# An eight-core hybrid decoder layer: the first 1024 tokens in another load order, and the last LayerNorm step shared out anew

## The edit

- The first two cuts are loaded in quarters of 2048 columns. The order of GpSimd's queue becomes: first cut with the two k weights, q weights 0 and 1, second cut, q weights 2 to 7, the two v weights, then the other cuts. The work follows: k and q blocks 0 and 1 of cut 0, the same four blocks of cut 1 quarter by quarter into four banks (`group`), q blocks 2 to 7 of both cuts, then v of both.
- SyncE loads qscale first. The other constants wait for the first v tile (`p_v` 1); the two copies of the caches wait for `a_pv` 8 and go behind the small stores. ScalarE and VectorE begin with a wait for qscale alone; the negations of the sinks move to the first attention unit.
- For tiles 0 to 15 GpSimd adds b, and the store waits for it. For tile 16 ScalarE writes no normalized tile: VectorE does (z - mean) * g and then * rs + b in four column quarters, and each quarter has its own store.

The diff, without the declarations of semaphores:

```diff
@@ -30,10 +30,17 @@
     return 4 * (2 * j + half) + r
 
 
+
+GROUP = [("k", 0, 1), ("k", 1, 1), ("q", 0, 1), ("q", 1, 1)]
+
+
 def work_order():
 
     w = [("setup",)]
-    for n in range(NCUT):
+    w += [("k", 0, 0), ("k", 1, 0), ("q", 0, 0), ("q", 1, 0), ("group",)] + GROUP
+    w += [("q", b, n) for b in range(2, 8) for n in range(2)]
+    w += [("v", t) for n in range(2) for t in TILES_OF[n]]
+    for n in range(2, NCUT):
         w += [("k", j, n) for j in range(2)]
         w += [("v", t) for t in TILES_OF[n]]
         w += [("q", b, n) for b in range(8)]
@@ -73,7 +80,7 @@
                 w += [("lb", prev)]
         w += [("la", t)]
         prev = t
-    w += [("lb", prev)]
+    w += [("last", q) for q in range(4)]
     return w
 
 
@@ -290,7 +298,25 @@
 
             for it in WORK:
                 kind, o_ = it[0], ORD[it]
-                if kind in ("k", "q", "z"):
+                if it in GROUP:
+                    continue
+                if kind == "group":
+                    gb = []
+                    for gi in GROUP:
+                        if gi[0] == "k":
+                            gb.append(take(XB[gi], (a_k, ORD[gi])))
+                        else:
+                            k_, val = QV[gi]
+                            gb.append(take(XB[gi], ((a_q if k_ else v_q), val)))
+                    for quarter in range(4):
+                        e.wait_ge(d_xq[1][quarter], 16)
+                        for gi, b in zip(GROUP, gb):
+                            wv = slot(gi[1]) if gi[0] == "k" else wq[:, gi[1]]
+                            for kc in range(4 * quarter, 4 * quarter + 4):
+                                ins = e.matmul(bank(b), lhsT=wv[:, kc, :], rhs=xcut(1)[:, kc, :], start=kc == 0, stop=kc == 15)
+                            if quarter == 3:
+                                ins.then_inc(p_k if gi[0] == "k" else p_q, 1)
+                elif kind in ("k", "q", "z"):
                     b_, n = it[1:]
                     o, w = CUTS[n]
                     xv = xcut(n)
@@ -311,10 +337,9 @@
                         b = take(XB[it], (v_z1, o_))
                         sig = p_z
                     for kc in range(16):
-                        if kind == "k" and n == 0:
-                            if kc % 4 == 0:
-                                e.wait_ge(d_x[kc // 4 if kc < 4 else NCUT - 1 + kc // 4], 16)
-                        elif kind == "k" and kc == 0:
+                        if kind == "k" and n == 0 and kc % 4 == 0:
+                            e.wait_ge(d_xq[0][kc // 4], 16)
+                        elif kind == "k" and n >= 2 and kc == 0:
                             e.wait_ge(d_x[n], 16)
                         ins = e.matmul(bank(b)[:, 0:w], lhsT=wv[:, kc, :], rhs=xv[:, kc, :], start=kc == 0, stop=kc == 15)
                     ins.then_inc(sig, 1)
@@ -454,7 +479,7 @@
 
 
         def prog_act(e):
-            e.wait_ge(d_const, 16 * 6)
+            e.wait_ge(d_qs, 16)
             for it in WORK:
                 kind, o_ = it[0], ORD[it]
                 if kind == "k":
@@ -551,6 +576,8 @@
                     e.wait_ge(v_nm, o_)
                     e.activation(out=nmr[:, t:t + 1], in_=nmean[:, t:t + 1], func=AF.Identity, bias=0.0, scale=rs[:, t:t + 1]).then_inc(a_nr, 1)
                     e.wait_ge(a_nr, o_)
+                    if t == 16:
+                        continue
                     if t >= 2:
                         e.wait_ge(d_y[t % 2], 16 * (t // 2))
                     for nb in range(2):
@@ -560,9 +587,7 @@
 
 
         def prog_dve(e):
-            e.wait_ge(d_const, 16 * 6)
-            e.tensor_scalar(out=nsnk[:], in0=nsnk[:], scalar1=-1.0, scalar2=None, op0=ALU.mult).then_inc(v_neg, 1)
-            e.tensor_scalar(out=nsnks[:], in0=nsnks[:], scalar1=-1.0, scalar2=None, op0=ALU.mult).then_inc(v_neg, 1)
+            e.wait_ge(d_qs, 16)
             for it in WORK:
                 kind, o_ = it[0], ORD[it]
                 if kind == "k":
@@ -592,8 +617,12 @@
                     u = it[1]
                     t, j, h_ = u
                     k, lo = UN[u] % 2, unit_lo(u)
-                    e.wait_ge(v_neg, 2)
-                    e.wait_ge(d_id, 48)
+                    if o_ == 1:
+                        e.wait_ge(d_const, 16 * 5)
+                        e.tensor_scalar(out=nsnk[:], in0=nsnk[:], scalar1=-1.0, scalar2=None, op0=ALU.mult).then_inc(v_neg, 1)
+                        e.tensor_scalar(out=nsnks[:], in0=nsnks[:], scalar1=-1.0, scalar2=None, op0=ALU.mult).then_inc(v_neg, 1)
+                        e.wait_ge(v_neg, 2)
+                        e.wait_ge(d_id, 48)
                     if o_ > 2:
                         e.wait_ge(v_n, 4 * (o_ - 2))
                     sk = nsnk[:, (2 * j + h_) * 4:(2 * j + h_) * 4 + 4] if t < 16 else nsnks[:, 4 * j:4 * j + 4]
@@ -715,8 +744,25 @@
                     e.wait_ge(d_gb, 32)
                     y8 = yt[t % 2].rearrange("p (k e) -> p k e", k=8)
                     e.tensor_tensor(out=y8, in0=y8, in1=gvec, op=ALU.mult).then_inc(v_lg, 1)
-                    e.wait_ge(v_lg, o_)
-                    e.tensor_tensor(out=yt[t % 2], in0=yt[t % 2], in1=bvec, op=ALU.add).then_inc(v_lb, 1)
+                elif kind == "last":
+
+                    def first(q):
+                        yq = yt[0][:, q * 512:(q + 1) * 512].rearrange("p (k e) -> p k e", k=2)
+                        e.scalar_tensor_tensor(out=yq, in0=pre(16, q).rearrange("p (k e) -> p k e", k=2), scalar=nmean[:, 16:17],
+                                               in1=gvec[:, 2 * q:2 * q + 2, :], op0=ALU.add, op1=ALU.mult).then_inc(v_l1, 1)
+
+                    q = it[1]
+                    if q == 0:
+                        e.wait_ge(v_nm, 17)
+                        e.wait_ge(d_y[0], 16 * 8)
+                        first(0)
+                    if q < 3:
+                        first(q + 1)
+                    e.wait_ge(a_rs, 17)
+                    e.wait_ge(v_l1, q + 1)
+                    yq = yt[0][:, q * 512:(q + 1) * 512]
+                    e.scalar_tensor_tensor(out=yq, in0=yq, scalar=rs[:, 16:17], in1=bvec[:, q * 512:(q + 1) * 512], op0=ALU.mult,
+                                           op1=ALU.add).then_inc(v_l2, 1)
 
 
         def prog_pool(e):
@@ -728,15 +774,27 @@
                 src_ap = w_d[src] if i < R_WO else wo_d[1][:, (i - R_WO) * 2048:(i - R_WO + 1) * 2048]
                 e.dma_start(out=RING[:, i % NRING, :], in_=src_ap).then_inc(d_w[i % NRING], 16)
 
-            e.dma_start(out=XT[:, 0:2048], in_=xt_d[:, 0:2048]).then_inc(d_x[0], 16)
+            def x_quarter(n, q):
+                lo = 16 * CUTS[n][0] + 2048 * q
+                e.dma_start(out=XT[:, lo:lo + 2048], in_=xt_d[:, lo:lo + 2048]).then_inc(d_xq[n][q], 16)
+
+            def q_load(b_):
+                e.dma_start(out=YC[:, b_ * 2048:(b_ + 1) * 2048], in_=w_d[4 + b_]).then_inc(d_q[b_], 16)
+
+            x_quarter(0, 0)
             ring_load(0)
             for q in range(1, 4):
-                e.dma_start(out=XT[:, 2048 * q:2048 * (q + 1)], in_=xt_d[:, 2048 * q:2048 * (q + 1)]).then_inc(d_x[NCUT - 1 + q], 16)
-            for i in range(1, 4):
-                ring_load(i)
-            for b_ in range(8):
-                e.dma_start(out=YC[:, b_ * 2048:(b_ + 1) * 2048], in_=w_d[4 + b_]).then_inc(d_q[b_], 16)
-            for n in range(1, NCUT):
+                x_quarter(0, q)
+            ring_load(1)
+            q_load(0)
+            q_load(1)
+            for q in range(4):
+                x_quarter(1, q)
+            for b_ in range(2, 8):
+                q_load(b_)
+            ring_load(2)
+            ring_load(3)
+            for n in range(2, NCUT):
                 o, w = CUTS[n]
                 e.dma_start(out=XT[:, 16 * o:16 * (o + w)], in_=xt_d[:, 16 * o:16 * (o + w)]).then_inc(d_x[n], 16)
             e.dma_start(out=identb[:], in_=id_d[:, :]).then_inc(d_id, 16)
@@ -759,19 +817,26 @@
             for nb in range(2, 4):
                 e.dma_start(out=XT[:, nb * 8192:(nb + 1) * 8192], in_=wo_d[nb]).then_inc(d_wo[nb], 16)
 
+            e.wait_ge(d_gb, 32)
+            for t in range(16):
+                e.wait_ge(v_lg, t + 1)
+                e.tensor_tensor(out=yt[t % 2], in0=yt[t % 2], in1=bvec, op=ALU.add).then_inc(g_lb, 1)
+
 
         def prog_sp(e):
-            for dst, src in ((nsnk[:], snk_d[:, :]), (nsnks[:], snks_d[:, :]), (nslope[:], ss_d[:, :]),
-                             (qscale[:], qs_d[:, :]), (cwt[:], cw_d.rearrange("p (c t) -> p c t", c=8)),
+            e.dma_start(out=qscale[:], in_=qs_d[:, :]).then_inc(d_qs, 16)
+            e.wait_ge(p_v, 1)
+            for dst, src in ((nsnk[:], snk_d[:, :]), (nsnks[:], snks_d[:, :]), (nslope[:], ss_d[:, :]), (cwt[:], cw_d.rearrange("p (c t) -> p c t", c=8)),
                              (csall[:, :, 0:32], sct_d.rearrange("p (c r) -> p c r", c=8))):
                 e.dma_start(out=dst, in_=src).then_inc(d_const, 16)
```

(21 more changed lines are left out.)

## The program it belongs to

```python
proj = jnp.einsum('bld,de->ble', x, w_in)            # D_MODEL 2048
gb, gc, h, z_c, q, k, v, z_a, gate_c, gate_a = jnp.split(proj, ...)
conv_out, conv_state = short_conv(gc * h, conv_prev, conv_w)
y_c = jax.nn.silu(z_c) * gb * conv_out
o, k_state, v_state = attend_fn(q, k, v)             # window 128, sinks, ALiBi, 16 heads, 4 KV heads
y_a = jax.nn.silu(z_a) * o
merged = (jax.nn.sigmoid(gate_c) * jnp.einsum('blc,cd->bld', y_c, w_conv_out)
          + jax.nn.sigmoid(gate_a) * jnp.einsum('bla,ad->bld', y_a, w_attn_out))
out = jnp.einsum('bld,de->ble', merged, w_out)
y = layer_norm(ALPHA * x + out, ln_g, ln_b)          # (z - mean) * rsqrt(var + eps) * g + b
# also returned: the last 128 keys and values of each prompt, and for each sample
# sequence the cached keys and values without their first 8 rows, with 8 new rows behind
```

## Where the time went without the edit

| what | before |
|---|---|
| time, median of 3 runs | 1924.1 us (1897.63 to 1924.77) |
| the profiled execution | 1900.37 us; span of its slowest core 1898.8 us |
| spans of the 8 cores | 1891.8 to 1898.8 us |
| granted clock, mean of a core | 0.984 to 0.987 |
| TensorE busy | 1808.6 us (95%) |
| VectorE, ScalarE, GpSimd busy | 751.0, 451.4, 90.3 us |

### Its profile

How to read it: one execution, slowest core, us unless ns; L and a number is a source line. 1 busy time by engine, 2 the same in 40 slices (tenths; PEclk the granted TensorE clock), 3 DMA queues, 4 the chain that set the end, 5 groups by cost and what they waited for, 6 DMA issues and landing times.

```text
span 1898.8 us, 29599 instructions; the slowest of 8 cores (1891.8 to 1898.8 us)
## 1 busy us (share of the span) xinstructions
PE 1808.6 (95%) x10384; PEld 945.9 (50%) x10384; DVE 751.0 (40%) x1864; ACT 451.4 (24%) x1127; POOL 90.3 (5%) x172
## 2 busy tenths in 40 slices
PE   5599999999999999999999999999999999999894
PEld 2245745545545545555444444455566666444341
DVE  0000157667667665344212121212222222167776
ACT  0011135545555553011111111111111111012222
POOL 3000000000000000000000000000000000000000
PEclk9799999999999999999999999999999999999997
DMA  9980053212112022222345444547444443756533
GB/s 157 159 144 1 13 89 46 30 18 46 21 26 46 13 35 45 37 45 34 56 68 87 78 67 79 89 67 110 69 67 67 67 67 56 142 149 208 166 115 110
DMA packets 40557, 141.77 MB, mean 75 GB/s; under 512 B 5792, under 2 KB 9376, under 8 KB 37152
## 3 DMA queue, kind: packets, MB, share of 16 engines
q0 software_dynamic: 27008, 97.36, 32.1%
q1 hardware_dynamic: 13408, 42.51, 7.8%
HBM read 218.72 MB, written 22.42 MB: 127 GB/s over the span
## 4 chain that ended last, share of the span: by engine, by line
PE 77%; DVE 7%; issue 6%; ACT 5%; DMA 3%; another core or an unknown queue 1%; DVEq 0%; POOL 0%; ACTq 0%; SPq 0%; POOLq 0%
PE ps L424 25%; PE ps L413 20%; PE ps L319 14%; PE ps L432 12%; DVE RING L717 2%; DMA QA<-x 2%; PE ps L329 2%; PE ps L452 2%; DMA RING<-w 1%; ACT SCR L483 1%; ACT RING L557 1%; ACT RING L559 1%; PE ps L373 1%; DVE XT L703 1%
## 5 line engine op out<-in xcount | busy, mean ns | idle before, releaser
L413 PE MATMUL ps<-XT,RING 128*128 128x512 bf16 (+2 forms) x2560 | 494.2, 347 | 0.0
L424 PE MATMUL ps<-XT,RING 128*128 128x512 bf16 (+2 forms) x2560 | 483.7, 347 | 0.0
L424 PEld LDWEIGHTS ps<-XT,RING 128*128 128x128 bf16 x2560 | 250.5, 98 | 220.1
L413 PEld LDWEIGHTS ps<-XT,RING 128*128 128x128 bf16 x2560 | 241.8, 98 | 208.9 <-issue 11.9
L687 DVE SCALAR_TENSOR_TENSOR SCR<-SCR,ps 128x512 f32<-128x512 f32 (+2 forms) x80 | 48.6, 607 | 481.8 <-PE ps L432 481.8
L319 PE MATMUL ps<-XT,RING 128*128 128x512 bf16 (+2 forms) x800 | 157.1, 359 | 25.3 <-DMA RING<-w 15.7
L483 ACT ACTIVATE SCR<-SCR,nm 128x257 f32<-128x257 f32 (+1 forms) x272 | 133.5, 493 | 168.8 <-DVE nm L607 158.4
L541 ACT ACTIVATE SCR<-ps 128x512 f32<-128x512 f32 (+2 forms) x80 | 42.7, 533 | 426.1 <-PE ps L424 426.1
L319 PE MATMUL ps<-XT,YC 128*128 128x512 bf16 (+2 forms) x640 | 121.2, 352 | 20.6 <-DMA YC<-w 20.6
L729 POOL DMA_DIRECT2D RING<-w x140 | 74.5, 539 | 1267.5 <-PE ps L413 544.5
L432 PE MATMUL ps<-YC,RING 128*128 128x512 bf16 (+2 forms) x640 | 130.7, 347 | 0.0
(11 more groups left out here) (116 smaller groups left out, 1323.6 us busy)
## 6 DMA issues: line engine op xcount, KB each, us to landing
RING<-w POOLq DMA_DIRECT2D x140, 512.0 KB, 6.0
y<-RING SPq DMA_DIRECT2D x17, 1024.0 KB, 4.7
XT<-x SPq DMA_DIRECT2D x17, 512.0 KB, 5.2
YC<-x SPq DMA_DIRECT2D x17, 256.0 KB, 6.4
QA<-x SPq DMA_DIRECT2D x17, 256.0 KB, 6.9
YC<-w POOLq DMA_DIRECT2D x8, 512.0 KB, 64.6
XT<-xt POOLq DMA_DIRECT2D x2, 2048.0 KB, 91.8
XT<-wo POOLq DMA_DIRECT2D x2, 2048.0 KB, 27.6
```

The source lines that it names most:

```text
L413: ins = e.matmul(bank(b)[:, 0:w], lhsT=slot(i)[:, kc, :], rhs=xcut(n)[:, kc, :], start=kc == 0, stop=kc == 15)
L424: ins = e.matmul(bank(b)[:, 0:w], lhsT=slot(i)[:, kc, :], rhs=xcut(n)[:, kc, :], start=kc == 0, stop=kc == 15)
```

## Timing with the edit

Run time went down by 3.8%.

| what | before | after |
|---|---|---|
| time, median | 1924.43 us (1897.63 to 1933.77, 4 runs) | 1842.85 us (1841.15 to 2203.51, 4 runs) |
| after : before | | 0.9618, 95% interval 0.9493 to 0.9743 |
| profiled execution; span of its slowest core | 1900.37; 1898.8 us | 1842.67; 1841.1 us |
| TensorE busy | 1808.6 us (95%) | 1798.6 us (98%) |
| VectorE, GpSimd busy | 751.0, 90.3 us | 716.6, 164.3 us |

The chip has a slower state, in which one die runs at a lower granted clock (0.81 to 0.82 in the execution of 2203.51 us), and the undisturbed executions of before took 1897.6 to 1902.2 us here and later, so the ratio of the table, which still counts two times of before near 1924 us, flatters the change. Against some 1898 to 1900 us it wins about 56 us, a ratio of 0.970, and 57.7 us between the two profiled spans.

The account below looks back on a forecast made before the run. The prediction took the kernel as bound by TensorE except at its two ends. It counted 20 us gained at the start and 20 us at the end, from 1897.6 to 1900 us, giving 1857 us, range 1840 to 1884.

Parts of the forecast that it names:

- loads freed at the start: First loads: with two cache copies out of the traffic and the second cut earlier, TensorE waits less; 20 us gained.
- VectorE relieved at the end: Last stage: without adding b VectorE no longer lags TensorE, and the last tile goes in quarters; 20 us gained.
- That leaves some 23 us of waiting ... I count 20 us gained.: Start: TensorE runs on from the second k weight after about 26 us; of 44.7 us waits some 23 stay.
- 27 us of traffic: Start: two cache copies of 2.0 MB each leave the DMA traffic, about 27 us of it at 145 GB/s.
- the clock: Start: with TensorE running on, the clock no longer falls to 0.50; no time was given for this.
- The second cut ahead of six q weights: Start: each of six q weights then feeds two cuts, 6.9 us of matmuls for 3.6 us of loading.
- VectorE is behind by 12 us ... so the 12 us go, and perhaps 4 of a stall: End: without b, 2.29 us per tile, VectorE's lag of 12 us goes, and perhaps 4 of a full-bank stall.
- The price that was missing: End: GpSimd's addition of b, unpriced in the profile; up to about 6.5 us per tile hides behind two output buffers.
- the strongest way to the other side: GpSimd's addition takes 10 us or more and slows VectorE; end's gain and 20 us more lost, start's halved: 1910 us.
- The last tile: 4 to 5 us less: End: eight quarters of about 0.65 us replace two full-width passes, first stores hidden; 4 to 5 us less.

## Looking back

### Why the prediction was right, and where it was too small

It forecast 1857 us, from a gain of 20 us at each end (from 1897.6 to 1900 us that sum gives 1857.6 to 1860). The kernel took 1842.85 us, a gain of about 56 us. It is faster as forecast, and both mechanisms, loads freed at the start and VectorE relieved at the end, were seen at work; but both terms were too small, the one for the start by far more. The two errors point the same way, so nothing cancelled, and the time came within 3 us of the lower edge of the range of 1840 to 1884 us.

Two terms are used below. The first stage ends where TensorE starts the conv branch; the last stage runs from TensorE's first matmul with w_out to the end. Their lengths are medians of the eight cores unless the slowest core is named.

**The main cause of the outcome: the copies of the caches left the first 60 us of DMA traffic.** With only that edit made to the kernel before, it took 1872.6 us (0.986 of before, 0.9842 to 0.9877), and the conv branch started 25.5 us earlier, at 206.7 instead of 232.2 us. The DMA engines moved 171 GB/s from 10 to 60 us with the copies and 170 without, and GpSimd's queue, which loads the weights and x, 4.96 MB beside the copies and 8.35 MB without: nearly each byte copied was a byte not loaded. As an estimate, 3.93 MB of copies at 170 GB/s are 23.1 us. The Trainium skill, "DMA: Bandwidth & Descriptors", section "Issuing engines are not separate DMA queues", says that DMAs from several engines run on the same 16 DMA engines and that issuing from several saves only the sequencer's time for issuing; the trace agrees, as a copy in SyncE's queue took from GpSimd's loads.

**The step that missed: "That leaves some 23 us of waiting ... I count 20 us gained."** The start gave 30.9 us, and 32.4 between the slowest cores of the two kernels, whose traces divide it. The copies were priced at 27 us of traffic, close to the 25.5 us that they were worth, but the sum then took only 20 us for copies and order together, from 44.7 us of waits. Three things are missing in it. The 44.7 less 23 are 21.7, so some 2 us went in rounding. Some 5 more are waits: 18.4 us of them stayed and not 23. TensorE could run on at 25.8 us, as forecast (26), but the first block's 16 matmuls, put at 3.5 us, took 7.5 us, four times 1.87, so less of that time was waiting. The other 5.8 us come from what the prediction named and did not price, the clock. TensorE's matmuls up to the conv branch took 188.8 us before and 183.0 after. Before, its granted clock fell to 0.66 and 0.50 while it waited from 50 to 70 us; in the 10 us behind, at a mean of 0.82, it did 39 matmuls where 48 fit, and the mean was 0.71 again between 90 and 100 us. "TensorE: Matmul & The Clock Gate" of the Trainium skill, section "What's actually happening", has the engine at 1.2 GHz when idle and 2.4 GHz when busy, and the trace agrees: from 60 to 70 us, when TensorE had been idle since 48 us and stayed so until 68.4, the clock stood at 0.50, and in the busy stretches at 1.00.

**"The second cut ahead of six q weights": true, but a small part.** With the old order and the copies still away, the conv branch started at 207.7 us and the kernel took 1848.9 us: the order is worth 6.4 us there. TensorE then waited 24.0 us for loads instead of 18.4, so once the copies are gone the loads nearly keep up in either order. With the copies ahead of all loads and the new order it started at 225.6 us, 6.6 before the 232.2 of the kernel before, but those two kernels differ in the place of the copies and the constants as well. The constants, for which ScalarE had waited 42.9 us before, are worth nothing by themselves: with them early or late, the old order without copies reached the conv branch at 206.7 and 207.7 us. With ScalarE so late, TensorE still never waited for a bank in the first 150 us. How the order's share divides between the quarters and the pairing of cuts was not tried.

**"VectorE is behind by 12 us ... so the 12 us go, and perhaps 4 of a stall": the 12 us went, the stall was worth 8.** TensorE's part of the last stage shrank from 243.8 to 235.5 us, 8.3 against the 4 forecast, and the stretch behind its last matmul from 27.6 to 11.3 us. Before, TensorE stopped twice behind full banks in the middle of the stage, for 2.95 and 2.06 us, and the 16 matmuls behind each stop took 5.30 us instead of 3.62: 5.0 us of waits and 3.4 of slow matmuls, which the prediction again left out. (A third stop, early in the stage, stands in both kernels, with 2.4 us before and 3.0 after.) TensorE in the kernel before (columns: start us, us, engine, line, operation, count, idle before and its releaser):

```profile
1710.82 27.79 PE L452 MATMUL ps<-XT,SCR 128*128 128x512 bf16 x128
...
1755.71 3.62 PE L452 MATMUL ps<-RING,XT 128*128 128x512 bf16 x16
...
1765.73 5.30 PE L452 MATMUL ps<-XT 128*128 128x512 bf16 x16 [2.95 <-DVE XT L703]
...
1776.55 5.30 PE L452 MATMUL ps<-RING,XT 128*128 128x512 bf16 x16 [2.06 <-DVE QA L703]
```

With b back on VectorE alone the last stage took 21.3 us more and the kernel, in one run, 1866.1 us, so the 2.29 us per tile are the cause. They did it in one part of the stage. The first eight tiles get their first two banks ahead of time, and then only two more each: there TensorE needs 6.9 us per tile (128 matmuls, four tiles, in 27.79 us), and VectorE, which has to finish a whole tile each time, needed 10.4:

```profile
1718.29 2.29 DVE L717 TENSOR_TENSOR RING<-RING,YC 128x2048 f32<-128x2048 f32 x1 [1.89 <-ACT RING L559]
...
1728.73 2.29 DVE L717 TENSOR_TENSOR RING<-RING,YC 128x2048 f32<-128x2048 f32 x1 [2.23 <-ACT RING L559]
```

For the last nine tiles, of four banks each, VectorE's turn of 13.2 us was already the shorter one against TensorE's 13.8, but 0.6 us per tile could not work off the backlog. (VectorE's wait of 26 us for x early in the stage is not behind it: by 1680 us it had caught up and waited 2.0 us for TensorE at a bank.) Without b VectorE needed 8.1 us per tile in the first part, where it did not wait for x, still more than TensorE, but only some 11 in the second (the prediction had 10.9), and by about 1765 us it waited for TensorE again.

**The price that was missing.** GpSimd's addition took 4.53 us for 128x2048, below the 6.5 us up to which the prediction had it hidden, and it slowed nothing that ran beside it: VectorE's `ALPHA * x + bank` took 0.68 us on average before and after. The additions did not run beside VectorE's product with g, which ended before each of them began, so these traces do not show what that pair would cost. The Trainium skill, "GPSIMD Engine Reference", section 3.1, gives 4497 ns for this addition on GpSimd and 2293 ns on VectorE; the traces agree, with 4528 and 2293 ns. So the strongest way to the other side, an addition of 10 us, was far off.

**"The last tile: 4 to 5 us less": right.** With the last tile normalized and stored whole the last stage took 4.0 us more, and the kernel 1848.1 us, in one run.

Taken one after the other, the copies give 25.5 us, the new order with the late constants 5.4, the quarters 3.0 and b on GpSimd 21.3. These are successive steps from the kernel before to the one after, so that they add up to 55.2 us is no test. A test is the run with the start alone changed: the kernel took 1867.6 us and its last stage 272.1 us, as long as before, so nothing won at the start was given back at the end.

### What to carry to other kernels

While TensorE waits for loads, other bytes on the DMA engines are paid for nearly in full, as here, whichever queue issues them: before reordering loads, move what nobody needs yet out of that stretch, and count its bytes over the total rate. Price a stall with the slow matmuls behind it, not by its wait alone; here this was missing at both ends. In each part of a stage ask which engine's turn per tile is the longer one, as a backlog from one part can last to the end of the next: a cheap pass moved to an idle engine can be worth that backlog and a stall of the main engine as well, even where the idle engine needs twice as long for it.

### What the runs showed of the hardware

- The total DMA rate from 10 to 60 us, on the profiled slowest cores, was 171 GB/s with the copies from DRAM to DRAM beside the casting loads, 166 to 170 with the copies away, and 159 with the copies ahead of all loads; in that last run the first ring weight landed 24 us later.
- In the first 30 us the granted clock stands at 1.00 in the profile, but the matmuls behind the first load are slow. TensorE's matmuls of the kernel before, from 10 to 33 us (min/median/max ns): the median is 631 ns, and 379 ns later. So in these traces the column did not show that the first matmuls ran slowly; the durations did.

```profile
L319 PE MATMUL ps<-XT,RING x31: 379/631/634, 14.5 to 33.0; 128*128 128x512 bf16 x31
```
- The 16 matmuls behind each stall of 2 to 3 us in the last stage of the kernel before took 5.30 us, where 16 took 3.62 us otherwise, so each such stall cost some 1.7 us more than its wait.
